# A fused decoder layer on one core: output norm in halves, mixing in twelve parts with additions on GpSimd, first norm and router end reordered

## What was changed

The output norm works on half the heads at a time: the head sums are taken from `Y0` itself, the root comes from one Sqrt on ScalarE and a reciprocal on VectorE in place of Ln and Exp, and `ln_w`, `ln_b`, the bonus and the gate `g` are joined beforehand on GpSimd into one factor and one summand. The eight halves become twelve pieces of 4 matmuls each in two banks, the first of them two levels earlier; GpSimd adds the memory pieces. The first norm handles each of the two token tiles as it lands, with the Sqrt table loaded ahead, and ScalarE copies out half of the transposes; the first projection begins with the parts that are there. The transposes of the bias `b1` move from the end of the router to behind the first expert chunk, and parts of the first expert's preparation move behind its later chunks. The last addition and the stores go in four pieces. The third early expert chunk and the later ones wait for `y_summed`; the last `w_out` chunk waits for the last piece.

```diff
+PIECES = [(1, 4 * n + 2 * h, 2, C_PDIL, 2, 4 * n + 2 * h) for n in range(2) for h in range(2)]
+PIECES += [(2, 4 * n + mt, 1, C_PMEM + n, 4, mt) for n in range(2) for mt in range(4)]
+PIECE_PLACES = {("level", 3, 2): (0,), ("level", 3, 3): (1,), ("level", 3, 4): (2,), ("inner", 3): (3,),
+                ("chain", 0): (4,), ("chain", 1): (5,), ("chain", 2): (6,), ("chain", 3): (7,), ("sums", 0): (8,),
+                ("squares", 0): (9,), ("squares", 1): (10, 11)}
...
 # VectorE, output norm
-            own.link(tt(Y[:, :, i * P:(i + 1) * P], Y[:, :, i * P:(i + 1) * P],
-                        bank(4 + i).rearrange("p (k n) -> p k n", k=4), ALU.add))
-        dve.wait_ge(sem("dve_steps"), own.n)
-        nc.vector.tensor_copy(g.y_rwkv, Y).then_inc(sem("y_summand"), 1)
-        half_out(("outputs", 0))
+            tt(Y[:, :, i * P:(i + 1) * P], Y[:, :, i * P:(i + 1) * P],
+               bank(4 + i).rearrange("p (k n) -> p k n", k=4), ALU.add).then_inc(sem("y_summand"), 1)
+        dve.wait_ge(sem("y_summand"), 2)
+        dve.wait_ge(sem("piece_mixed"), 4)
         for q in range(2):
+            c = slice(2 * q, 2 * q + 2)
             dve.wait_ge(sem("y_summed"), q + 1)
+            own.link(stt(g.y_rwkv[:, c], cut(bank(6 + q), k=2), -1.0 / HD, Y[:, c], ALU.mult, ALU.add))
+            tt(g.kT[:, c], g.y_rwkv[:, c], g.y_rwkv[:, c], ALU.mult).then_inc(sem("y_squared"), 1)
+        dve.wait_ge(sem("gains_set"), 1)
+        for q in range(2):
+            c = slice(2 * q, 2 * q + 2)
+            piece_out(("sums" if q == 0 else "squares", 0))
+            dve.wait_ge(sem("y_root"), q + 1)
+            own.link(nc.vector.reciprocal(g.kT[:, c], g.kT[:, c]))
+            own.link(tt(g.y_rwkv[:, c], g.y_rwkv[:, c], g.kT[:, c], ALU.mult))
+            own.link(tt(g.y_rwkv[:, c], g.y_rwkv[:, c], g.gT[:, c], ALU.mult))
+            tt(g.y_rwkv[:, c], g.y_rwkv[:, c], g.dec[:, c], ALU.add).then_inc(sem("y_rwkv_set"), 1)
+        piece_out(("squares", 1))
...
-        own.link(tt(g.y_rwkv, g.y_rwkv, g.kT, ALU.mult))
-        own.link(tt(g.y_rwkv, g.y_rwkv, bc(param("rwkv_ln_w"), SEQ), ALU.mult))
-        own.link(tt(g.y_rwkv, g.y_rwkv, bc(param("rwkv_ln_b"), SEQ), ALU.add))
-        own.link(tt(g.y_rwkv, g.y_rwkv, g.dec, ALU.add))
-        tt(g.y_rwkv, g.y_rwkv, g.gT, ALU.mult).then_inc(sem("y_rwkv_set"), 1)
...
 # ScalarE, output norm
-        own.link(nc.scalar.activation(g.kT, cut(bank(6, 2), k=4), ACT.Ln, bias=g.eps_gn, scale=1.0 / HD))
-        nc.scalar.activation(g.kT, g.kT, ACT.Exp, scale=-0.5).then_inc(sem("y_root"), 1)
+        nc.scalar.activation(g.stat[:, 60:61], g.stat[:, 63:64], ACT.Sqrt)
+        for q in range(2):
+            act.wait_ge(sem("var_done"), q + 1)
+            nc.scalar.activation(g.kT[:, 2 * q:2 * q + 2], cut(bank(6 + q), k=2), ACT.Sqrt, bias=g.eps_gn,
+                                 scale=1.0 / HD).then_inc(sem("y_root"), 1)
...
 # ScalarE, first norm
-        act.wait_ge(sem("x_in"), 16)
-        mean_square(0, x)
+        nc.scalar.activation(g.stat[:, 60:61], g.stat[:, 63:64], ACT.Sqrt)
+        for i in range(NT):
+            act.wait_ge(sem(f"x{i}_in"), 16)
+            own.link(nc.scalar.activation(g.sq, x[:, i], ACT.Square, accum_out=g.stat[:, i:i + 1]))
+            nc.scalar.activation(g.stat[:, 4 + i:5 + i], g.stat[:, i:i + 1], ACT.Sqrt, bias=g.eps_norm,
+                                 scale=1.0 / D).then_inc(sem("x_root_set"), 1)
...
 # TensorE, output norm
+        piece(("sums", 0))
         for q in range(2):
-            ins = mm(bank(6 + q), g.head_ones, g.rT[:, 2 * q:2 * q + 2], start=True, stop=True)
-        ins.then_inc(sem("var_done"), 1)
-        pe.wait_ge(sem("y_rwkv_set"), 1)
+            pe.wait_ge(sem("y_squared"), q + 1)
+            mm(bank(6 + q), g.head_ones, g.kT[:, 2 * q:2 * q + 2], start=True, stop=True) \
+                .then_inc(sem("var_done"), 1)
+            piece(("squares", q))
+        pe.wait_ge(sem("y_rwkv_set"), 2)
...
 # SyncE
         sp.wait_ge(sem("y_done"), 2)
         for t in range(HI):
+            if t == 3:
+                sp.wait_ge(sem("y_summed"), 2)
...
 # GpSimd
+        own.link(ptt(g.dec, g.dec, bc(param("rwkv_ln_b")), ALU.add))
+        own.link(ptt(g.dec, g.dec, g.gT, ALU.mult))
+        ptt(g.gT, g.gT, bc(param("rwkv_ln_w")), ALU.mult).then_inc(sem("gains_set"), 1)
+        for m in range(4, len(PIECES)):
+            first = PIECES[m][1]
+            t = g.kT[:, m - 4] if m < 8 else g.rT[:, m - 8]
+            pool.wait_ge(sem("piece_out"), m + 1)
+            ptt(g.hT[:, first], g.hT[:, first], t, ALU.add).then_inc(sem("piece_mixed"), 1)
...
 # TensorE, end of the router (the 16 transposes of b1 go behind up(0, 0))
-        pe.wait_ge(sem("b1_in"), 32)
-        for n in range(16):
...
+        turn_quarter(3)
         route_quarter(2)
-        turn_quarter(3)
         route_quarter(3)
...
 # VectorE, end
-        for i in range(NT):
-            dve.wait_ge(sem("all_added"), 1)
-            tt(x[:, i], x[:, i], bank(2 * i, 2), ALU.add).then_inc(sem("out_set"), 1)
+        for n in range(2 * NT):
+            i, c = n // 2, slice(512 * (n % 2), 512 * (n % 2) + 512)
+            dve.wait_ge(sem("added"), n + 1)
+            tt(x[:, i, c], x[:, i, c], bank(n), ALU.add).then_inc(sem("out_set"), 1)
```

More of the change, by code:

```diff
@@ L80 @@
 C_RWKV, C_QK, C_V, C_MQ, C_MK, C_MV, C_GATE = 0, 7, 13, 16, 18, 20, 22
[L81 to L87, removed]
+C_PDIL, C_PMEM, C_PRWKV, C_OUT, NMIX = 34, 35, 37, 39, 43
+PIECES = [(1, 4 * n + 2 * h, 2, C_PDIL, 2, 4 * n + 2 * h) for n in range(2) for h in range(2)]
[3 more added lines that the diff above has]
+                ("squares", 0): (9,), ("squares", 1): (10, 11)}
 MIX = ((0, 0), (0, 4))
@@ L232, in chunk_source @@
                 return columns(w_kv, (n - C_MK) * CW)
+            if n < C_PDIL:
+                return columns(w_in, (n - C_GATE) * CW + C_MK * CW)
             if n < C_PMEM:
-                return columns(w_in, (n - C_GATE) * CW + C_MK * CW)
-            if n < C_PDIL:
+                return columns(a["p_dil"][0], 0, 1024)
+            if n < C_PRWKV:
                 return columns(a["p_mem"][0], (n - C_PMEM) * 512, 512)
-            if n < C_PRWKV:
-                return columns(a["p_dil"][0], 0, 1024)
             if n < C_OUT:
@@ L347, in mixer @@
     x, hT, ident, cols = g.x, g.hT, g.ident, g.cols
-    POOL_ROWS = 5
+    POOL_ROWS, ACT_ROWS = 5, 11
     def wait_rows(engine):
         engine.wait_ge(sem("first_rows_in"), 16 * POOL_ROWS)
-        engine.wait_ge(sem("rows_in"), 16 * (len(ROWS) + 2 - POOL_ROWS))
+        engine.wait_ge(sem("rows_in"), 16 * (ACT_ROWS - POOL_ROWS))
+        engine.wait_ge(sem("late_rows_in"), 16 * (len(ROWS) + 2 - ACT_ROWS))
     def load_rows(engine, names, loaded):
@@ L366, in wait_used @@
         def wait_used(n):
-            if n < C_PMEM:
+            if n < C_PDIL:
                 sp.wait_ge(sem("proj_done"), n + 1)
             elif n < C_PRWKV:
-                sp.wait_ge(sem("half_done"), max(m for m in range(8) if HALVES[m][2] == n) + 1)
+                sp.wait_ge(sem("piece_done"), max(m for m in range(len(PIECES)) if PIECES[m][3] == n) + 1)
             elif n < C_OUT:
@@ L374, in wait_used @@
                 sp.wait_ge(sem("out_done"), n - C_OUT + 1)
-        sp.dma_start(x, a["x"][0].rearrange("(i p) n -> p i n", p=P)).then_inc(sem("x_in"), 16)
+        for i in range(NT):
+            sp.dma_start(x[:, i], a["x"][0][i * P:(i + 1) * P, :]).then_inc(sem(f"x{i}_in"), 16)
+        load_rows(sp, list(ROWS)[ACT_ROWS:], "late_rows_in")
         wait_rows(sp)
@@ L452, in turned_out @@
                    bc(param(gain)[:, 2 * q:2 * q + 2], SEQ), ALU.mult).then_inc(sem(name + "_turned_out"), 1)
-        norm(0, x, cut(g.zs[:, 0:NT * D], i=NT), "x")
+        for i in range(NT):
+            dve.wait_ge(sem("x_root_set"), i + 1)
+            own.link(nc.vector.reciprocal(g.stat[:, 12 + i:13 + i], g.stat[:, 4 + i:5 + i]))
+            ts(cut(g.zs[:, 0:NT * D], i=NT)[:, i], x[:, i], g.stat[:, 12 + i:13 + i], None, ALU.mult) \
+                .then_inc(sem("x_normed"), 1)
         dve.wait_ge(sem("cols_set"), 1)
-        turned_out("x", hT, "ln1", 0)
+        for q in (0, 2):
+            dve.wait_ge(sem("x_turned"), q + 1)
+            tt(hT[:, 2 * q:2 * q + 2], cut(bank(4), k=2), bc(param("ln1")[:, 2 * q:2 * q + 2], SEQ), ALU.mult) \
+                .then_inc(sem("x_even_out"), 1)
         norm(1, g.memx, g.memx, "mem")
@@ L526, in mixer_vector @@
             dve.wait_ge(sem("rk_summed"), q + 1)
[L527 removed]
+            tt(g.dec[:, 2 * q:2 * q + 2], cut(bank(6 + q), k=2), g.vT[:, 2 * q:2 * q + 2], ALU.mult) \
+                .then_inc(sem("skip_set"), 1)
         squares, roots = (g.t1, g.t3), (g.t2, g.tmp)
@@ L595, in mixer_vector, with piece_out @@
         own.link(ins)
-        def half_out(place):
-            for m in HALF_PLACES.get(place, ()):
-                gb, first, _, _, _ = HALVES[m]
+        def piece_out(place):
```

(104 more changed lines are left out.)

31 lines of the change are left out of this document (9 added, 22 removed).

## The program it belongs to

```python
h = rms_norm(x, ln1); z = h @ w_in
y = rwkv7_scan(r, decay, k, v, -kk, kk * a)                  # 8 heads of 64
mu, var = mean(y), mean((y - mu)**2)                         # per head
y_rwkv = ((y - mu) * rsqrt(var + GN_EPS) * ln_w + ln_b + bonus) * g
mixed = (g0 * (y_rwkv @ p_rwkv) + g1 * (y_dil @ p_dil)       # g0, g1, g2: sigmoid gates
         + g2 * (y_mem @ p_mem))
x = x + mixed @ w_out
x = x + moe_ffn(rms_norm(x, ln2), ...)                       # top 4 of 32, clamped SwiGLU
```

## The kernel as it stood

| | |
|---|---|
| median of three runs | 1439.6 us (1436.43 to 1442.17) |
| profiled execution: time, span | 1438.93 us, 1436.9 us |
| TensorE matmul / weight load busy | 91% / 49% |
| VectorE / ScalarE / GpSimd busy | 25% / 21% / 1% |
| mean granted TensorE clock | 0.985 |
| moved by DMA | 453.27 MB, mean 315 GB/s |

### Its profile

How to read it: one execution, slowest core, us unless ns; L and a number is a source line. 1 busy time by engine, 2 the same in 40 slices (tenths; PEclk the granted TensorE clock), 3 DMA queues, 4 the chain that set the end, 5 groups by cost and what they waited for, 6 DMA issues and landing times.

```text
span 1436.9 us, 21327 instructions
## 1 busy us (share of the span) xinstructions
PE 1311.5 (91%) x8986; PEld 709.1 (49%) x8986; DVE 357.2 (25%) x828; ACT 305.1 (21%) x491; POOL 15.9 (1%) x51
## 2 busy tenths in 40 slices
PE   6999998999977899989999999999999989998997
PEld 5887777788756733333334333333333333333332
DVE  2337754422334411121112111211111111111211
ACT  2030122421110211132122212211221131112221
POOL 4000000000000000000000000000000000000000
PEclk9999999999998899999999999999999999999999
DMA  8534241112237379999999999999999999999995
GB/s 279 165 129 161 92 146 59 60 61 84 66 142 279 118 270 425 425 429 427 426 429 429 427 428 429 427 428 429 427 428 429 428 427 429 429 427 429 429 427 240
DMA packets 71198, 453.27 MB, mean 315 GB/s; under 512 B 4121, under 2 KB 43117, under 8 KB 46573
## 3 DMA queue, kind: packets, MB, share of 16 engines
q1 hardware_dynamic: 70384, 450.90, 76.5%
q0 software_dynamic: 704, 1.61, 0.4%
q10 hardware_dynamic: 60, 0.01, 0.0%
HBM read 451.46 MB, written 1.05 MB: 315 GB/s over the span
## 4 chain that ended last, share of the span: by engine, by line
PE 80%; DMA 10%; issue 4%; ACT 3%; DVE 3%; ACTq 0%; DVEq 0%; SPq 0%
PE banks L1617 25%; PE banks L1630 14%; PE banks L891 8%; PE banks L950 6%; DMA arena<-w 5%; DMA shared_arena<-w 5%; PE banks L1607 4%; PE banks L1588 3%; PE banks L1640 3%; PE banks L889 2%; PE banks L1184 2%; PE banks L1037 2%; PE banks L1072 1%; ACT arena L1508 1%; PE banks L1163 1%
## 5 line engine op out<-in xcount | busy, mean ns | idle before, releaser
L1617 PE MATMUL banks<-shared_arena 128*64 128x512 f32 x1280 | 294.3, 608 | 3.0 <-DMA shared_arena<-w 2.3
L1433 DVE TENSOR_TENSOR arena<-banks,shared_arena 128x512 f32<-128x512 f32 x64 | 44.0, 688 | 738.8 <-PE banks L1640 738.8
L1617 PEld LDWEIGHTS banks<-shared_arena 128*64 128x64 f32 x1280 | 90.4, 137 | 196.7 <-issue 188.4
L1617 PE MATMUL banks<-arena,shared_arena 128*64 128x512 f32 x768 | 171.6, 595 | 3.0 <-DMA arena<-w 3.0
L1630 PE MATMUL banks<-shared_arena 128*64 128x512 f32 x640 | 146.2, 597 | 16.7 <-DVE arena L1407 11.1
L1508 ACT ACT_TABLE_LOAD x32 | 41.1, 1283 | 480.7 <-PE banks L1617 480.7
L1617 PEld LDWEIGHTS banks<-arena,shared_arena 128*64 128x64 f32 x768 | 53.3, 137 | 116.9 <-issue 109.2
L891 PE MATMUL banks<-arena 128*128 128x256 f32 x480 | 107.8, 387 | 0.8 <-DVE arena L451 0.8
L891 PEld LDWEIGHTS banks<-arena 128*128 128x128 f32 x480 | 93.4, 195 | 16.2 <-issue 1.9
L950 PE MATMUL banks<-arena 128*128 128x256 f32 x384 | 92.5, 386 | 0.8 <-ACT shared_arena L793 0.8
L1630 PE MATMUL banks<-arena,shared_arena 128*64 128x512 f32 x384 | 87.7, 598 | 5.2 <-DVE arena L1407 5.2
(11 more groups left out here) (323 smaller groups left out, 1119.1 us busy)
## 6 DMA issues: line engine op xcount, KB each, us to landing
shared_arena<-w SPq DMA_DIRECT2D x120, 2048.0 KB, 24.9
arena<-w SPq DMA_DIRECT2D x72, 2048.0 KB, 25.3
arena<-w_in SPq DMA_DIRECT2D x30, 1024.0 KB, 5.2
arena<-w_mem_kv SPq DMA_DIRECT2D x4, 1024.0 KB, 5.1
arena<-w_out SPq DMA_DIRECT2D x4, 1024.0 KB, 5.6
arena<-p_mem SPq DMA_DIRECT2D x2, 1024.0 KB, 5.1
arena<-p_rwkv SPq DMA_DIRECT2D x2, 1024.0 KB, 5.0
arena<-x SPq DMA_DIRECT2D x1, 1024.0 KB, 5.1
```

Source lines behind the costliest of these rows:

```text
L1433: tt(cut(g.hb.rearrange("p a n -> p (a n)"), k=8), cut(bank(TURN_BANK[h]), k=8), bias.unsqueeze(2).broadcast_to([P, 8, CAP]), ALU.add).the ...
L1617: ins = mm(bank(H_BANK[h])[CAP * gr:CAP * gr + CAP, :], g.x_cols[:, k, :], w[:, k % 2, h, gr], start=(k == 0), stop=(k == KD - 1))
```

## On the chip

Run time went down by 0.78%.

The changed kernel took 1429.8 us (median of seven runs, 1426.43 to 1433.04) against 1441.86 us of the kernel before in seven runs (1436.43 to 1444.23). The ratio is 0.9922, with a 95% interval of 0.9904 to 0.994: faster by 0.78%, about 11 us. The sum had 16.8.

A forecast was written before the change was run, and what follows sets the result against it. The expert stage, streaming at 425 to 430 GB/s, was to keep its length, so savings in the serial path before it or the tail come off the end: 1439.6 - 16.8 = 1422.8 us, predicted 1423, range 1416 to 1430.

The forecast's parts named there:

- First norm: Start of the kernel: first projection begins near 13 us in place of 17.40, minus 4.5 us.
- Pieces in the recurrence: Recurrence levels: two added places cost 4.0 us, four shortened ones give back 6.9, minus 2.9 us.
- Output norm: From 415.3 us to the first mix: 18.2 us in place of 22.3, minus 4.0 us.
- Mix: After the output norm: TensorE idles about 3.5 us rather than 9.87 before it, so its 16.02 us lose about 1.
- End of the router: Before the first expert: b1 transposes leave the path, last quarter's transposes no longer wait behind a routing step, minus 2.7 us.
- Tail: End of the kernel: the last addition shrinks from 2.35 to about 0.7 us, minus 1.7 us.
- The slower side: GpSimd additions slow VectorE or come late, and late w_out holds back expert loads: about 1448 us; slower 0.02.
- the b1 term: Router end: the 1.94 us of b1 transposes leave the path, within the minus 2.7 us there.

## Review

### Why the prediction was right in direction and too large in size

The main cause of the measured outcome: the path ahead of the first expert became shorter, and the expert stage carries such a lead to the end unchanged. The first expert began at 494.68 us in place of 502.64, its activations 6.12 us earlier, and the last scatter, over 900 us later, 6.02 us earlier; the tail added 1.6. The kernel went from 1441.86 to 1429.8 us (ratio 0.9922, 0.9904 to 0.994), inside the forecast range of 1416 to 1430 and at its edge. The point forecast, 1423 us from a sum of 16.8 us, was too good by about 5.6 us against the 11.2 that the ratio gives. The step that failed is the one on TensorE's clock: the sum put its cost in the recurrence at nothing and counted on a gain of 1 us in the mix (the two groups of matmuls behind the output norm), while in the profiled executions the lower clock took back 3.8 us of the lead in the recurrence and 2.3 in the mix and the output projection. A second term, the 16 transposes of the experts' bias b1, was mis-sized. What was forecast, one by one:

- **First norm, minus 4.5 us: right.** The lead was 3.71 us at the first projection and 4.64 at the last round of the recurrence. With this part alone the kernel took 1434.96 us against 1438.95, ratio 0.997. Of two table loads of 1.28 us one is left, at 3.07 us, where the first had begun at 5.96. The Trainium skill, page ScalarE: Activation LUTs (What ACT_TABLE_LOAD costs), gives 1283 ns for one; the rows agree with it.
- **Pieces in the recurrence, minus 2.9 us: right while the clock was full, and then more than lost.** The lead grew from 4.64 to 7.43 us at the second of the four chain steps that end the recurrence, 2.79 us as sized. From there to the last addition of the recurrence's output it fell to 3.62: this stretch took 23.90 us in place of 20.09. With the same pieces moved out of two levels and into the first two steps of the chain, the same instructions took 18.22 us, with the last 32 records of the output at 2.34 us. So the 3.8 us went to the clock, for which the sum had nothing here.
- **Output norm, minus 4.0 us: nearly right.** The stretch from the last addition of the recurrence's output to the mix is 19.05 us where 18.2 were forecast, and the two reciprocals took 3.35 and 3.34 us as sized. The head sums, the norm's first matmuls, 3.60 us at the lower clock in place of 1.88, are more than what is missing: with matmuls added that nobody reads they took 1.88 us, and the stretch 17.45.
- **Mix, minus 1 us because TensorE waits less ahead of it: wrong, in sign.** The wait did shrink, from 9.87 to 2.25 us, but the clock that was granted did not rise with it: the mix took 16.76 us in place of 16.02 and the first half of the output projection 15.57 in place of 14.05. The forecast saw the low clock as something that follows one long wait. The rows show it earlier, from 380 us on (0.88, then 0.69), in the chain of small 64x64 matmuls and short pieces, and it now lies on busy work: from 420 to 440 us 15.39 us busy at a clock of 0.74, where before it was 7.75 us at 0.70. Estimated from busy time and clock of the stretches from 380 to 520 us, 19.2 us are lost that way in the profiled execution after and 13.4 before.
- **End of the router, minus 2.7 us: mis-sized, since the transposes of b1 came back.** They do leave the router, but they stand in the first expert then, between two chunks of TensorE work (498.50 us, 1.94 us long). The stretch from the last quarter of the output projection to the first expert's activations shrank by 1.78 us only, from 47.46 to 45.68. With the transposes put back into the router, in a pair of kernels whose rows there are at the full clock, the way to the first expert was 1.00 us longer, against the 1.94 that they take inside it: no gain that the rows can tell from the clock.
- **Tail, minus 1.7 us: nearly right in size, by a somewhat different way.** From the last scatter to the end it is 6.3 us in place of 7.9. The four additions took 2.48 us together, no less than the two before (2.35), but they begin 1.13 us after the scatter in place of 2.31, and the smaller stores land in 2.2 us in place of 2.7.
- **The slower side: not seen.** GpSimd's addition of a 128x256 tile took 0.64 us, where VectorE needs 0.42 for a product of that size, and the profile shows nothing that waited for it. The Trainium skill, page GPSIMD Engine Reference (3.1 Elementwise), has GpSimd about twice as slow as VectorE in an addition of two float32 operands; 0.64 to 0.42 is 1.5 for this size. The expert loads started at 429.08 us in place of 420.51, and the first expert never waited for them.

That the clock holds back what the sum had, and not the late loads or GpSimd, is shown by two runs that leave those alone. With 22 matmuls added that nobody reads, in TensorE's waits from the chain to the mix, the kernel took 1422.03 us, 7.8 less than the changed kernel, at a clock of 1.00 from 380 to 440 us. With the same pieces moved out of two levels and into two steps of the chain it took 1420.29 us, at a mean clock of 0.990 to 0.993 against 0.983 to 0.986, and the mix took 14.08 us. That place doesn't secure the clock: the same kernel with the transposes of b1 put back into the router took 1425.4 us at 0.983 to 0.989, and its clock had fallen in the chain already (0.91 from 380 to 400 us). The kernel before gained only about 3 us from such added matmuls (1437.93 us, ratio 0.9977): of its low clock up to the mix most lay in a wait. With added matmuls in both, the change is worth some 14.5 us by the ratios, an estimate across two sets of runs. So of the 5.6 us that the forecast had too much, some 3 go to the clock by this measure, and the 2 that are left are about the size of the b1 term. A time of 1423 us was within reach of the same pieces, but at a mean clock of 0.990 to 0.994, which the changed kernel did not get.

What stays open: how much of the 11 us each part of the change is worth to the tenth, and what lets the clock fall in one execution and not in the next. The clock falls at different places in executions of the same recurrence, and moves the time by as much as one of the parts does. With the first norm alone changed, it fell to 0.53 between 400 and 420 us on the recurrence of the kernel before, so the shorter pieces are not shown to be its cause. The Trainium skill, page TensorE: Matmul & The Clock Gate (Part 1), tells of a clock with two levels and says that one kernel has different numbers of slow matmuls at its start from run to run; the runs here show such a spread in the mean clock, with 0.983 to 0.986 and 1426.43 to 1433.04 us for the changed kernel.

### What to carry to other kernels

A sum of durations holds at the clock at which the durations were taken: where a change shortens a wait in a stretch with a low granted clock, read what the low clock will fall on next, since it need not go away with the wait. Work put between small matmuls does two things: it takes time, and in the two runs with more of it in the chain the clock was higher. Where two places cost the same, try the one in the thinner stretch (here 8 to 9.5 us for two pieces' worth of work moved from the levels into the chain). And a task that moves from ahead of a stage to a place inside it has left the path only if something else was idle there.

### What the runs showed of the hardware that was not expected

Added TensorE work made the kernel faster: 22 float32 matmuls of 128x256 more, and 7.8 us less. The same chain, instruction by instruction, ran at a clock of 1.00 from 380 to 400 us in one kernel's profiled execution and at 0.91 in that of another, which differs only from the router on.
